# Modulation matmuls of a hybrid attention layer issued four contraction tiles at a time in four column groups

## The diff under test

In shift, scale and gate chunks the two matmuls of an even unit are no longer issued at that unit. At the odd unit that follows, TensorE waits for both units' loads and issues four matmuls, one into each of the four row groups. Both slots are then released together, by an increment of 2. A stage planned behind an even unit therefore runs ahead of that unit's matmuls. The ring has 12 slots before and after; the order of the stream, the other engines and all other products are as they were.

```diff
--- before.py
+++ after.py
@@ -524,23 +524,33 @@
 
 
                 bank = bank_of(kind, c)
+                if kind in ("shift", "scale", "gate"):
+                    if a == 1:
+                        if CHUNK_NO[kind, c] >= 2:
+                            pe.wait_ge(*chunk_read(*CHUNKS[CHUNK_NO[kind, c] - 2]))
+                        pe.wait_ge(silu_ready, 1)
+                    for v in (u - 1, u):
+                        pe.wait_ge(raw_full[v % RAWS], 16 * (v // RAWS + 1))
+                    for k in range(2 * a - 2, 2 * a + 2):
+                        row = 32 * (k % 4)
+                        ins_ = mm(ps[row:row + 2, bank, :], silu_c[:, k, :], raw[:, (u - 1 + k % 4 // 2) % RAWS, k % 2 * N:k % 2 * N + N],
+                                  start=k < 4, stop=k >= KT - 4)
+                    return ins_
                 if kind == "uq" and a == 0:
 
                     pe.wait_ge(*((uq_out, 1) if c == 2 else (ks_roped, 2)))
                 elif kind != "uq" and a == 0 and CHUNK_NO[kind, c] >= 2:
                     pe.wait_ge(*chunk_read(*CHUNKS[CHUNK_NO[kind, c] - 2]))
                 if a == 0:
-                    pe.wait_ge(*{"shift": (silu_ready, 1), "scale": (silu_ready, 1), "gate": (silu_ready, 1), "uq": (cq_F_out, 1),
-                                 "wb": (swa_out, GROUPS), "wa": (tb_free, TB_NO["mla_out", 0] + 1)}.get(kind, (h_hi, KT)))
+                    pe.wait_ge(*{"uq": (cq_F_out, 1), "wb": (swa_out, GROUPS), "wa": (tb_free, TB_NO["mla_out", 0] + 1)}.get(kind, (h_hi, KT)))
                 pe.wait_ge(raw_full[u % RAWS], 16 * (u // RAWS + 1))
-                tokens = {"shift": silu_c, "scale": silu_c, "gate": silu_c, "uq": cq_F, "wb": b_F, "wa": a_F, "wo": m_F}.get(kind, own)
-                groups = 4 if kind in ("shift", "scale", "gate") else 2
+                tokens = {"uq": cq_F, "wb": b_F, "wa": a_F, "wo": m_F}.get(kind, own)
                 for k in (2 * a, 2 * a + 1):
                     if kind == "wo" and k % 4 == 0:
                         pe.wait_ge(tb_free, TB_NO["m_T", k // 4] + 1)
-                    row = P // groups * (k % groups)
-                    ins_ = mm(ps[row:row + (2 if groups == 4 else OWN), bank, :], tokens[:, k, :], raw[:, u % RAWS, k % 2 * N:k % 2 * N + N],
-                              start=k < groups, stop=k >= 2 * UNITS_OF[kind, c] - groups)
+                    row = OWN * (k % 2)
+                    ins_ = mm(ps[row:row + OWN, bank, :], tokens[:, k, :], raw[:, u % RAWS, k % 2 * N:k % 2 * N + N],
+                              start=k < 2, stop=k >= 2 * UNITS_OF[kind, c] - 2)
                 return ins_
 
 
@@ -670,9 +680,12 @@
                         pe.wait_ge(kpe_roped, 1)
                         pe.wait_ge(ks_out, 2)
                     done = window_unit(u, a, 0, 4)
+                elif kind in ("shift", "scale", "gate"):
+                    if a % 2:
+                        chunk_unit(u, kind, c, a).then_inc(w_used, 2)
                 elif kind != "kpe":
                     done = chunk_unit(u, kind, c, a)
-                if not is_pieced(u) and kind != "kpe":
+                if not is_pieced(u) and kind not in ("kpe", "shift", "scale", "gate"):
                     done.then_inc(kv_used if is_kv(u) else w_used, 1)
 
                 for stage, i in PE_AT.get(u, ()):
```

## The computation

```python
D_MODEL, SEQ, CTX_LEN = 2048, 512, 256
def reference(x, c, ctx, c_ctx, w_ada, b_ada, norm_g, w_in, b_in, ...):
    s_c, s_cc = jax.nn.silu(c), jax.nn.silu(c_ctx)
    shift, scale, gate = jnp.split((s_c @ w_ada[l] + b_ada[l])[:, None, :], 3, axis=-1)   # w_ada 2048 x 6144
    shift_c, scale_c, gate_c = jnp.split(s_cc @ w_ada[l] + b_ada[l], 3)
    h = _rmsnorm(x, norm_g[l]) * (1 + scale) + shift
    h_c = _rmsnorm(ctx, norm_g[l]) * (1 + scale_c) + shift_c
    lat = _branch_inputs(h, w_in[l], ...)     # h @ w_in (2048 x 9280), split; c_q, c_kv, k_pe, gates, q_s, k_s, v_s
    cx = _branch_inputs(h_c, w_in[l], ...)
    ...                                       # latent attention a_heads, windowed attention b_heads
    out = _merge(a_heads, gate_a, b_heads, gate_b, mg_a, mg_b, w_branch_a[l], w_branch_b[l], w_out[l])
    x = x + gate * out
    return _rmsnorm(x, final_g)
```

## The kernel as it stood

| | before |
|---|---|
| time, median of 3 | 611.43 us (610.87 to 612.15) |
| profiled execution, its own time | 613.36 us |
| its span on the slowest core (2) | 611.8 us |
| spans of the 8 cores | 600.5 to 611.8 us |
| PE busy | 512.4 us (84%) |
| DVE, ACT, POOL busy | 250.0, 123.5, 71.4 us |
| HBM read | 173.95 MB, 285 GB/s over the span |
| modulation matmuls (L542, `raw,small`) | 384 instructions, 82.5 us busy |

### Profiler output for the unedited kernel

The page is one execution under the profiler, slowest core; times in us unless marked ns, Lnnn a source line. Parts: engine busy times, 40 slices in busy tenths (PEclk is TensorE's granted clock), DMA queues, the critical chain, the costliest instruction groups (busy, mean ns, idle before and its releaser), DMA issues.

```text
span 611.8 us, 8110 instructions; the slowest of 8 cores (600.5 to 611.8 us)
## 1 busy us (share of the span) xinstructions
PE 512.4 (84%) x2608; PEld 264.3 (43%) x2608; DVE 250.0 (41%) x412; ACT 123.5 (20%) x240; POOL 71.4 (12%) x69
## 2 busy tenths in 40 slices
PE   2326679999889799999998899889999999986672
PEld 0001134345456478676665454444655445421110
DVE  1332461341526151434234447686335315463213
ACT  0423121220313131221112223332114010000001
POOL 0000161352526211120110000000000000000000
PEclk9998989999989899999999899989999999999997
DMA  8999999889855984586799989999968999999991
GB/s 229 299 303 341 325 329 302 246 258 260 263 189 172 333 291 168 192 288 234 256 315 328 331 281 315 340 359 322 350 241 294 311 352 335 301 325 332 336 358 39
DMA packets 49047, 175.00 MB, mean 286 GB/s; under 512 B 6640, under 2 KB 7024, under 8 KB 48112
## 3 DMA queue, kind: packets, MB, share of 16 engines
q1 hardware_dynamic: 47360, 167.28, 82.3%
q10 hardware_dynamic: 1648, 7.21, 4.3%
HBM read 173.95 MB, written 0.52 MB: 285 GB/s over the span
## 4 chain that ended last, share of the span: by engine, by line
PE 58%; DMA 19%; SPq 6%; DVE 6%; issue 4%; ACT 3%; POOL 2%; DVEq 0%; ACTq 0%; POOLq 0%
PE ps L542 22%; DMA raw<-in_stream 15%; PE ps L565 11%; PE ps L590 5%; PE ps L591 4%; PE ps L643 3%; PE ps L654 3%; DMA q_g<-in_q_g 3%; SPq L491 2%; PE ps L578 2%; SPq L475 2%; POOL w_ckv L506 2%; PE ps L700 1%; SPq L487 1%; PE ps L789 1%
## 5 line engine op out<-in xcount | busy, mean ns | idle before, releaser
L542 PE MATMUL ps<-raw,small 128*2 128x512 f32 x384 | 82.5, 649 | 44.0 <-DMA raw<-in_stream 36.5
L542 PE MATMUL ps<-raw,own 128*64 128x512 f32 x480 | 117.5, 615 | 0.0
L542 PEld LDWEIGHTS ps<-raw,own 128*64 128x64 f32 x480 | 30.2, 139 | 49.7 <-issue 47.4
L542 PEld LDWEIGHTS ps<-raw,small 128*2 128x2 f32 x384 | 9.4, 83 | 88.9 <-issue 88.5
L542 PE MATMUL ps<-raw,m_F 128*64 128x512 f32 x128 | 34.5, 610 | 14.1 <-DMA raw<-in_stream 13.1
L565 PE MATMUL ps<-w_ckv,main_hi 128*128 128x512 f32 x120 | 40.9, 423 | 0.0
L590 PE MATMUL ps<-main_hi,w 128*128 128x320 f32 x128 | 37.7, 317 | 0.0
L591 PE MATMUL ps<-main_hi,w 128*128 128x256 f32 x128 | 35.0, 281 | 0.0
L565 PEld LDWEIGHTS ps<-w_ckv,main_hi 128*128 128x128 f32 x120 | 21.6, 194 | 21.0 <-issue 17.3
L506 POOL TENSOR_TENSOR w<-raw,w 128x448 fp32r<-128x448 f32 x11 | 18.5, 1684 | 102.0 <-ACT w L824 102.0
L590 PEld LDWEIGHTS ps<-main_hi,w 128*128 128x128 f32 x128 | 24.0, 188 | 5.7 <-issue 5.7
(11 more groups left out here) (242 smaller groups left out, 819.6 us busy)
## 6 DMA issues: line engine op xcount, KB each, us to landing
raw<-in_stream SPq DMA_DIRECT2D x303, 512.0 KB, 9.0
x_main<-in_x_main SPq DMA_DIRECT2D x4, 1280.0 KB, 15.0
w_uk<-in_w_uk ACTq DMA_DIRECT2D x1, 2048.0 KB, 11.2
w_uv<-in_w_uv ACTq DMA_DIRECT2D x1, 2048.0 KB, 11.3
bias_bc<-in_bias_bc ACTq DMA_DIRECT2D x15, 128.0 KB, 7.3
x_rest<-in_x_rest SPq DMA_DIRECT2D x4, 256.0 KB, 18.4
x_own<-in_x_own ACTq DMA_DIRECT2D x1, 512.0 KB, 9.8
fin_g<-in_final_g ACTq DMA_DIRECT2D x1, 512.0 KB, 12.8
```

What stands on the lines that cost most here:

```text
L542: ins_ = mm(ps[row:row + (2 if groups == 4 else OWN), bank, :], tokens[:, k, :], raw[:, u % RAWS, k % 2 * N:k % 2 * N + N], start=k < grou ...
```

## A guess before measuring

TensorE was taken to set the pace between 80 and 180 us; five rounds at 1.9 us less give 9.5 us, minus 0.5 us for busier DMA, so 9.0 us less: 602.4 us, range 599.0 to 607.5.

## On the chip

Run time went down by 1.0%.

| | before | after |
|---|---|---|
| time, median | 611.15 us (610.45 to 612.15, 4 runs) | 605.21 us (603.65 to 605.94, 4 runs) |
| ratio, 95% interval | | 0.9898 [0.9872, 0.9924] |
| span of the slowest core | 611.8 us (core 2) | 602.1 us (core 5) |
| median span of the 8 cores | 604.9 us | 598.2 us |
| modulation matmuls, busy | 82.5 us | 57.0 us |

The kernel is 5.9 us (1.0%) faster.

A forecast was written before the change was run, and what follows sets the result against it.

The forecast's parts named there:

- Where it counts: Between 80 and 180 us: only fusings inside the five rounds of the single w_ckv buffer count; DMA-bound stretches gain nothing.
- Two of the fusings pay in a round, not four: In each round units 1 to 5 go from five isolated groups to three; units 6, 7 and 0 lie under the split.
- The size of a round's gain: In each of five rounds: 2 x 0.95 = 1.9 us less, 9.5 us in all.
- with more idle PE: At the split's 3.25 us: one group of four is covered instead of units 6, 7 and 0, leaving more idle time.
- The stream between the rounds: In each round: nine units, 4.7 MB, take 14.9 us at 317 GB/s, under the 17.0 us that remain.
- busier DMA in the first round: In the first of the five rounds: 0.5 us taken off the gain.
- Passing the gain on: Behind the rounds: the DMA-bound stretches only shift, so the 9.0 us gain reaches the end.
- The rival of the prediction: Rounds and late gate chunks: releases in twos starve the DMA queue of slots, 614 us; slower by over 0.2% given 0.05.

## Afterwards

### Why the prediction was right, and which term was mis-sized

**The outcome.** The change made the kernel 5.9 us faster, 605.21 against 611.15 us (ratio 0.9898 [0.9872, 0.9924]). The forecast was 602.4 us, 9.0 us less, with 599.0 to 607.5 as range: direction and range held, the gain was overestimated by half.

**The main cause.** The kernel became faster since two modulation units now run on TensorE in the time of one, in a stretch where TensorE sets the pace (it was busy 28.48 of 30 us there). There the modulation units alternate with ckv pieces (six matmuls with 128 stationary columns each), and a round, the time from one split into the single buffer `w_ckv` to the next, holds eight modulation units; there are five rounds, and together they went from 95.0 to 87.0 us (medians over the eight cores). A modulation unit alone between two pieces held TensorE for 0.96 us, and two units together, one in each half of the four column groups, hold it for 0.97 us. With the same four matmuls in two of the four column groups, and all else as changed, they took 1.82 us and a round between two splits 19.1 us, more than the 18.5 before the change; so the overlap is the gain, not the new order or the release of slots in twos.

**Where it counts: right.** The prediction counted only the fusings in the rounds, where each split waits for the last piece of the unit before. The five chunks among the ckv pieces fused alone gave the same ratio as the whole change (0.9898 [0.9863, 0.9932], from two executions), the seven others fused alone gave 0.9999 [0.9962, 1.0037], although these took 14 and 12 us from the busy time of the modulation matmuls. The whole change took 25.5 us from that (82.5 to 57.0 on the slowest cores) and the kernel became 6 us faster: outside the rounds matmuls that end sooner mostly wait longer for the stream (TensorE's idle time ahead of modulation matmuls went from 44.0 to 53.1 us on these cores, from 42.9 to 50.7 as medians over eight). Waits of TensorE (us in all, times, longest), for the split before the change, and the three longest after it:

```profile
PE ps L565 <- POOL w_ckv L506: 8.6, 5, 2.4
...
PE ps L536 <- DMA raw<-in_stream: 53.1, 10, 10.5
PE ps L552 <- DMA raw<-in_stream: 15.5, 32, 1.3
PE ps L575 <- POOL w_ckv L506: 11.9, 5, 2.4
```

**Two of the fusings pay in a round, not four: right.** The prediction said that the units 6, 7 and 0 of a round lie under the split, and that what is saved on them turns into idle time. The five waits for the split grew from 8.6 to 11.9 us in all, four of them from 1.52 or 1.61 to 2.37 us each, while the last was 2.37 us already.

**The size of a round's gain: too small.** 2 x 0.95 = 1.9 us was forecast; a round at full clock went from 18.46 to 16.31, 2.15 us. A piece takes 1.59 us when a modulation unit stands next to it and 1.49 when it follows a piece directly (two in a row: 2.97 us), so each isolated unit that leaves gives 0.1 us more, 0.2 us of the 0.25 that a round gained beyond the forecast.

**The clock: the step that was missed.** The prediction expected one group of four ahead of the split, "with more idle PE", and put no price on that idle time. The idle time has one: the granted clock fell to 0.50 behind 18 of the 40 waits of 2.37 us on the eight cores, two or three on each, and such a round took 17.8 us, not 16.3. That is 1.5 us lost in two rounds of seven cores (three rounds of the eighth), 3.0 us, and it is shown to be the idle wait: with two matmuls on constants in the wait, which left 0.46 to 0.61 us idle, the clock was 1.00 from 95 to 165 us on all eight cores and rounds 2 to 5 took 16.3 to 16.4 us; the first, with no filled wait in it, took 18.4 to 19.9 us. The forecast of 9.0 us corrected by the terms that were measured, 5 x 0.25 us more for the rounds, 0.5 us that the DMA did not take and 3.0 us less for the clock, is 7.75 us, and that is what the rounds gave on the cores shown: 2.0 us in the first round, 2.15 and 2.16 in the fast ones, 0.66 and 0.72 in the slow ones, 7.7 us (94.6 to 86.9). Over the eight cores the sixth split came 8.1 us earlier. That the sum for the rounds came near this is in part luck: it was 1.75 us too small without the clock and left out 3.0 us for the clock.

**The stream between the rounds: right.** The forecast was that 4.7 MB would fit into the shorter round. Filled or not, the rounds of 16.3 us occurred with the DMA share at 0.94 or less over 95 to 165 us, so nothing there bears out the 0.5 us taken off for busier DMA in the first round. That round became 2.0 us shorter on the cores shown and 2.3 us as medians over the cores (21.0 to 18.7), but it scatters by 2.6 us between cores before and by 1.3 after.

**Passing the gain on: nearly right.** The prediction passed the whole gain of the rounds on to the end. Of 8.1 us at the sixth split 7.3 are left at the first projection on the core's own tokens, 7.4 at the first matmul of the output projection and 6.7 at the end (medians over the cores). The difference, 1.4 us, lies inside the scatter of several microseconds between cores, and so does the step from these 6.7 us to the 5.9 of the measured times, which go by the slowest core. No run isolates either, and together, 2.2 us, they are the larger part of the 3.1 us that the forecast missed by.

**The rival of the prediction**, a stream that lacks free slots since they are released in twos (614 us), did not come: the seven chunks outside the rounds, fused alone, release in twos as well, for a ratio of 0.9999, and within the rounds the stream moved 284 GB/s between 120 and 150 us where it had moved 263.

**Left open:** why the clock fell in every other round on most cores, while the wait was 2.37 us in each, and where the last 2.2 us between the rounds and the measured time went.

### To carry to other kernels

Matmuls with few stationary columns that stood between wide ones held TensorE as long in twos as in fours here (0.96 and 0.97 us); bring them together in distinct column groups, but count the gain only where TensorE and nothing else sets the pace, here two groups in each of five rounds. Follow the loop that remains: what lies under a fixed wait (a split, a load) turns into idle time. Then read the granted clock behind the wait that grows, since a longer idle wait can halve it and take back more than half of a round's gain; two matmuls on constants in the wait were worth more here than they cost (1.5 us for each slow round, while the other rounds stayed at 16.3).

### What the hardware showed that was not expected

TensorE's clock fell to 0.50 behind an idle wait of 2.37 us and stayed there until some 3 to 4 us later (0.50 from 117.7 to 120.5, back at 1.00 from 121.5), with a piece of six matmuls at 2.83 us instead of 1.53 to 1.6; in the kernel before it never fell behind the 32 waits of 1.52 to 1.61 us on the eight cores, and behind the eight of 2.37 us (the last on each core) it fell on two cores, on five where only the seven chunks outside the rounds were fused. The change that took work off TensorE thus lowered its clock from 1.00 to 0.95 over the stretch from 95 to 165 us, and adding work to it, two matmuls with 128 stationary columns for each wait, brought it back to 1.00 and made the rounds shorter.

The mean clock of the whole span says nothing of this: its median over the eight cores rose with the change from 0.949 to 0.965, since in the first 95 us it was 0.89 to 0.95 where it had been 0.75 to 0.80 on seven of the eight cores. That gave no time: the first split started at 77.9 us before and at 78.2 us after (medians over the cores), and with only the seven chunks outside the rounds fused the clock was 0.91 to 0.93 there too and the ratio 0.9999.
